# Reordering VectorE, ScalarE and TensorE work ahead of the experts in a one-core encoder layer

**Profiler page.** How to read it: one execution, slowest core, us unless ns; L and a number is a source line. 1 busy time by engine, 2 the same in 40 slices (tenths; PEclk the granted TensorE clock), 3 DMA queues, 4 the chain that set the end, 5 groups by cost and what they waited for, 6 DMA issues and landing times.

```text
span 1015.5 us, 15926 instructions
## 1 busy us (share of the span) xinstructions
PE 951.8 (94%) x5120; PEld 592.0 (58%) x5121; DVE 439.9 (43%) x1128; ACT 270.5 (27%) x561; POOL 81.4 (8%) x121
## 2 busy tenths in 40 slices
PE   6989999898899998994999999999999999999986
PEld 6878887566688985873544444444444444444442
DVE  3963223676558335377342433332233322333316
ACT  4433112867540233112211111112111121111110
POOL 0100000400002000035010000000000000000001
PEclk9999999999999999997999999999999999999997
DMA  9753223112213211248289999999999998999935
GB/s 347 260 134 120 84 83 98 59 36 80 84 34 111 91 33 66 69 162 335 68 310 421 420 421 421 421 423 421 419 423 422 422 421 345 421 422 423 422 110 219
DMA packets 55758, 255.90 MB, mean 252 GB/s; under 512 B 9312, under 2 KB 11360, under 8 KB 31136
## 3 DMA queue, kind: packets, MB, share of 16 engines
q1 hardware_dynamic: 49888, 248.60, 61.5%
q0 software_dynamic: 2752, 4.20, 1.2%
q10 hardware_dynamic: 3072, 2.46, 0.9%
HBM read 248.89 MB, written 11.34 MB: 256 GB/s over the span
## 4 chain that ended last, share of the span: by engine, by line
PE 86%; DVE 7%; ACT 3%; issue 2%; DMA 1%; POOL 1%; SPq 0%; ACTq 0%; DVEq 0%; POOLq 0%
PE PS L1830 23%; PE PS L1840 12%; PE PS L1446 9%; PE PS L1447 9%; PE PS L1448 9%; PE PS L1755 8%; PE PS L1553 2%; PE PS L1769 2%; PE PS L1569 2%; PE PS L1881 1%; PE PS L1668 1%; DVE w_lo L977 1%; PE PS L1832 1%; PE PS L1436 1%; PE PS L1656 1%
## 5 line engine op out<-in xcount | busy, mean ns | idle before, releaser
L1832 PE MATMUL PS<-units,Q 128*64 128x512 f32 x560 | 245.9, 592 | 0.0
L1830 PE MATMUL PS<-units,Q 128*64 128x512 f32 x400 | 175.9, 592 | 0.0
L1840 PE MATMUL PS<-units,Q 128*64 128x512 f32 x280 | 126.6, 596 | 5.9 <-DVE Q L1385 5.9
L1842 PE MATMUL PS<-units,Q 128*64 128x512 f32 x280 | 127.0, 598 | 0.0
L1830 PEld LDWEIGHTS PS<-units,Q 128*64 128x64 f32 x400 | 54.5, 137 | 105.8 <-issue 105.6
L1370 DVE TENSOR_TENSOR Q<-lnB,PS 64x256 f32<-64x256 f32 x70 | 26.8, 422 | 139.9 <-ACT lnB L886 139.9
L886 ACT ACTIVATE lnB<-PS 64x256 f32<-64x256 f32 x70 | 23.1, 381 | 217.5 <-PE PS L1832 217.5
L1832 PEld LDWEIGHTS PS<-units,Q 128*64 128x64 f32 x560 | 76.5, 137 | 0.0
L1840 PEld LDWEIGHTS PS<-units,Q 128*64 128x64 f32 x280 | 35.7, 136 | 68.6 <-issue 66.7
L1446 PE MATMUL PS<-aT_hi,w_hi 128*128 128x512 f32 (+1 forms) x200 | 71.4, 357 | 0.0
L1448 PE MATMUL PS<-aT_hi,w_lo 128*128 128x512 f32 (+1 forms) x200 | 71.0, 355 | 0.0
(11 more groups left out here) (263 smaller groups left out, 1644.5 us busy)
## 6 DMA issues: line engine op xcount, KB each, us to landing
units<-in_w_up SPq DMA_DIRECT2D x64, 1024.0 KB, 15.6
units<-in_w_down SPq DMA_DIRECT2D x64, 1024.0 KB, 13.5
units<-in_w_gate SPq DMA_DIRECT2D x48, 1024.0 KB, 14.5
H<-in_w_gate SPq DMA_DIRECT2D x16, 1024.0 KB, 15.1
units<-in_w_in SPq DMA_DIRECT2D x4, 2048.0 KB, 8.3
units<-in_xkv SPq DMA_DIRECT2D x3, 2048.0 KB, 14.2
units<-in_w_out SPq DMA_DIRECT2D x2, 2048.0 KB, 7.8
units<-in_xq SPq DMA_DIRECT2D x2, 2048.0 KB, 8.2
```

The source lines that it names most:

```text
L1830: nc.tensor.matmul(PS[0:HALF, s, :], xgT(u)[:, k, slots], gate[:, k, :], start=(k == 0), stop=(k == KC - 1))
L1832: last = nc.tensor.matmul(PS[HALF:P, s, :], xgT(u)[:, k, slots], up_w(u)[:, k, :], start=(k == 0), stop=(k == KC - 1))
L1840: nc.tensor.matmul(PS[0:HALF, 5 + s, :], hidT(u)[:, k, slots], down_w(u)[:, k, 0:512], start=(k == 0), stop=(k == FC - 1))
L1842: last = nc.tensor.matmul(PS[HALF:P, 5 + s, :], hidT(u)[:, k, slots], down_w(u)[:, k, 512:1024], start=(k == 0), stop=(k == FC - 1))
```

**Starting point.**

| what | value |
|---|---|
| median of three runs | 1019.38 us (1016.76 to 1019.65) |
| profiled execution | 1017.18 us, span 1015.5 us |
| TensorE busy | 951.8 us, 94% of the span |
| VectorE, ScalarE, GpSimd busy | 439.9, 270.5, 81.4 us |
| chain that ended last | TensorE 86%, VectorE 7%, ScalarE 3% |
| granted TensorE clock, mean | 0.983 |
| first matmul of the experts | 489.77 us |
| transpose of the second token tile (447.65 us) | 1.09 us, after a wait of 1.68 us for VectorE |
| transpose of the fourth token tile (462.07 us) | 1.09 us, after a wait of 0.54 us for VectorE |
| GpSimd writing `h2_lo` (444.15, 458.59, 467.28 us) | 2.37 us, 2.35 us, and 4.64 us for two |
| VectorE, routing: L1234 at 469.89 us, the same step at 473.70 us | 2.06 us, 0.19 us |
| matmuls of the first gather, start to start | 0.43 us up to 482.3 us, 0.23 us after |

**Task.**

```python
def kernel_math(x, mem, ...):
    h = layer_norm(x, ln_in_g, ln_in_b)                        # x is 512 x 1024, float32
    h = layer_norm(ALPHA * h + hybrid_mixer(h, ...), ...)      # 16 heads: 8 windowed, 8 dilated, then one output product
    h = layer_norm(ALPHA * h + memory_cross_attention(h, mem, xq, xkv, xo), ...)
    return layer_norm(ALPHA * h + hierarchical_moe(h, ...), ...)

def memory_cross_attention(h, mem, wq, wkv, wo):               # 4 heads of 256, 256 memory tokens
    q = (h @ wq).reshape(B, S, X_HEADS, X_HEAD_DIM)
    k, v = jnp.split(mem @ wkv, 2, axis=-1)
    s = jnp.einsum('bshd,bmhd->bhsm', q, k) * (X_HEAD_DIM ** -0.5)
    p = jax.nn.softmax(s, axis=-1)
    return jnp.einsum('bhsm,bmhd->bshd', p, v).reshape(B, S, D_MODEL) @ wo

def hybrid_mixer(...):                                         # the end of it
    ya = rms_norm(oa.reshape(B, S, 512), norm_a_g)             # RMS norm of each group of heads
    yb = rms_norm(ob.reshape(B, S, 512), norm_b_g)
    return jnp.concatenate([ya, yb], axis=-1) @ w_out

def hierarchical_moe(h, ...):                                  # 4 groups of 8 experts
    g_idx = lax.top_k(xt @ w_group + b_group, 1)               # best group of each token
    top_v, top_i = lax.top_k(e_sel, 2)                         # two best experts inside it
    y = y + (gate * (silu(xt @ w_gate[g, e]) * (xt @ w_up[g, e]))) @ w_down[g, e]   # over all experts
```

**Patch.** Six places are reordered. (1) Both copies of the first two `xv` products go to ScalarE, and VectorE splits the `xv1` weights ahead of two norms, and the `hT` tiles and the `qa` weights ahead of its one `xv` copy. (2) The four sums of squares of the first heads group are made one in each of four steps of the attention loop, and so are the four scalings by their RMS, three to six steps later than before. (3) In cross attention TensorE computes the values of a head between the scores of a later head and the next turn of probabilities, and VectorE copies turned probabilities ahead of the minima of a later head. (4) Only the first token tile is transposed for the router ahead of the last output product; the second follows it, and ScalarE copies it out. (5) `h2_lo` is written by VectorE, no longer by GpSimd: three tiles ahead of the routing, one while TensorE counts places. (6) Three short instructions of the routing move behind the picking of the first rows.

```diff
--- before.py
+++ after.py
@@ -41,12 +41,12 @@
 
 
 
-PLAN = [("memT", 4, "BB", None), ("xk", 8, "AD", None), ("bias", 2, "DD", None), ("xv", 2, "AD", None),
+PLAN = [("memT", 4, "BB", None), ("xk", 8, "AD", None), ("bias", 2, "DD", None), ("xv", 2, "AA", None),
         ("hT", 4, "BB", None), ("xv", 1, "A", None), ("hT", 4, "BB", None), ("xv", 1, "D", None), ("qa", 4, "AD", None), ("ka", 1, "A", None), ("va", 1, "D", None), ("qb", 4, "AD", None),
         ("kb", 4, "AD", None), ("vb", 4, "AD", None), ("yT", 4, "BB", (4, 5, 4, 5)), ("yT", 4, "BB", (6, 7, 4, 5)),
         ("mix", 7, "DD", None), ("h1T", 4, "BB", (4, 5, 6, 7)), ("mix", 1, "DD", None), ("h1T", 4, "BB", (4, 5, 6, 7)),
-        ("xq", 4, "AD", None), ("xq", 4, "AD", (4, 5, 6, 7)), ("xo", 7, "DD", None), ("h2T", 4, "AD", (5, 6, 7, 5)),
-        ("xo", 1, "DD", None), ("h2T", 2, "AA", None), ("h2T", 2, "AD", None)]
+        ("xq", 4, "AD", None), ("xq", 4, "AD", (4, 5, 6, 7)), ("xo", 7, "DD", None), ("h2T", 2, "AD", (5, 6)),
+        ("xo", 1, "DD", None), ("h2T", 2, "AA", (7, 5)), ("h2T", 2, "AA", None), ("h2T", 2, "AD", None)]
 JOBS, EVAC, BANK, _ring = {}, "", [], 0
 for _name, _n, _engines, _banks in PLAN:
     for _i in range(_n):
@@ -564,21 +564,12 @@
                 part = slice(NT * g, NT * g + NT)
                 link(nc.gpsimd.tensor_scalar(rms[:, part], ssq[:, part], 1.0 / 512, EPS, ALU.mult, ALU.add))
                 nc.gpsimd.tensor_tensor(rms[:, part], rms[:, part], half_neg[:, part], ALU.pow).then_inc(rms_ok, 1)
-            def split_h2(t):
-
-                pool.wait_ge(hi2_ok, t + 1)
-                nc.gpsimd.tensor_tensor(h2_lo[:, t, :], H[:, t, :], h2_hi[:, t, :].bitcast(F32), ALU.subtract).then_inc(lo2_ok, 1)
-
             for n in range(NT, 2 * NT):
                 layer_rstd(n)
             for t in range(NT):
-                if t == 2:
-                    split_h2(0)
                 layer_rstd(2 * NT + t)
-            for t in range(1, NT):
-                split_h2(t)
-
-            pool.wait_ge(lo2_ok, NT)
+
+            pool.wait_ge(hi2_ok, NT)
             for t in range(NT):
                 link(nc.gpsimd.memset(tile_q[32 * t:32 * t + 32, :], 1.0 * t))
             link(nc.gpsimd.iota(expert_q, [[0, 1]], base=0, channel_multiplier=1, allow_small_or_imprecise_dtypes=True))
@@ -685,9 +676,10 @@
             split_hi("xv1")
             for i in my_jobs("xv"):
                 job_copy(job_of("xv", i), xv[:, i % 2, 512 * (i // 2):512 * (i // 2) + 512], PS[:, BANK[job_of("xv", i)], :])
-                for j in range(2 * i, 2 * i + 4):
-                    tile_hi("hT", j, aT_hi)
-                if i == 0:
+                if i:
+                    for j in range(4 * i - 4, 4 * i):
+                        tile_hi("hT", j, aT_hi)
+                if i == 1:
                     split_hi("qa")
             for i in my_jobs("qa"):
                 job_copy(job_of("qa", i), flipped(qaT[:, i, :]), tiles(PS[:, BANK[job_of("qa", i)], :]), -HD ** -0.5)
@@ -754,8 +746,8 @@
                 if m == 20:
                     act.wait_ge(y_ok, 4)
                     load_norm(1, ln1_g, ln1_b)
-                    for t in range(NT):
-                        sum_squares(0, t)
+                if 20 <= m < 24:
+                    sum_squares(0, m - 20)
             for i in range(4):
                 tile_hi("yT", i, yT_hi, backwards=True)
             act.wait_ge(y_ok, 8)
@@ -831,11 +823,11 @@
                     logit_copy(0)
                     logit_copy(1)
                 if i == 6:
+                    split_h2(2)
                     logit_copy(2)
                 job_copy(job_of("h2T", i), half_tile(h2T, i),
                          PS[:, BANK[job_of("h2T", i)], :].rearrange("p (c s) -> p c s", c=4))
             logit_copy(3)
-            split_h2(2)
             split_h2(3)
 
             act.wait_ge(gexp_in, 1)
@@ -1009,18 +1001,16 @@
                 dve.wait_ge(job_done, job + 1)
                 nc.vector.scalar_tensor_tensor(biasrow[:, 512 * i:512 * i + 512], PS[0:16, BANK[job], :], -1.0,
                                                maskrow[:, 512 * i:512 * i + 512], ALU.mult, ALU.add).then_inc(evac_dve, 1)
+            split_lo("xv1")
             norm_apply(2)
             norm_apply(3)
-            split_lo("xv1")
+            for j in range(4):
+                tile_lo("hT", j, aT_hi, aT_lo)
+            split_lo("qa")
+            for j in range(4, 8):
+                tile_lo("hT", j, aT_hi, aT_lo)
             for i in my_jobs("xv"):
-                if i == 3:
-                    for j in range(4, 8):
-                        tile_lo("hT", j, aT_hi, aT_lo)
                 job_copy(job_of("xv", i), xv[:, i % 2, 512 * (i // 2):512 * (i // 2) + 512], PS[:, BANK[job_of("xv", i)], :])
-                if i == 1:
-                    for j in range(4):
-                        tile_lo("hT", j, aT_hi, aT_lo)
-                    split_lo("qa")
             dve.wait_ge(small_in, 16)
             link(nc.vector.tensor_scalar(nsink[:, :], nsink[:, :], -1.0, None, ALU.mult))
             for i in my_jobs("qa"):
@@ -1100,11 +1090,10 @@
                     sink_logits(m // 4)
                 if m >= 7 and m % 4 == 3:
                     divide(m // 4 - 1)
-                if m == 23:
+                if 26 <= m < 30:
+                    t = m - 26
                     dve.wait_ge(rms_ok, 1)
-                    for t in range(NT):
-                        nc.vector.tensor_scalar(Y[:, t, 0:512], Y[:, t, 0:512], rms[:, t:t + 1], None,
-                                                ALU.mult).then_inc(yn_ok, 1)
+                    nc.vector.tensor_scalar(Y[:, t, 0:512], Y[:, t, 0:512], rms[:, t:t + 1], None, ALU.mult).then_inc(yn_ok, 1)
             for i in range(4):
                 tile_lo("yT", i, yT_hi, yT_lo, backwards=True)
             divide(7)
@@ -1188,9 +1177,9 @@
             q_copy(7)
             split_lo("xo0")
             for h in range(XH):
+                turned(h)
                 if h + 2 < XH:
                     minima(h + 2)
-                turned(h)
                 if h >= 1:
                     o_copy(h - 1)
                 if h + 2 < XH:
@@ -1210,10 +1199,18 @@
                     dve.wait_ge(evac_dve, evacs("D", job_of("xo", i)))
                     norm(2 * NT + i - 4)
                 if i == 6:
-                    for j in range(4):
+                    for j in range(2):
                         h2_copy(j)
             for i in range(6, 8):
                 h2_copy(i)
+
+            def split_h2(t):
+
+                dve.wait_ge(hi2_ok, t + 1)
+                nc.vector.tensor_tensor(h2_lo[:, t, :], H[:, t, :], h2_hi[:, t, :].bitcast(F32), ALU.subtract).then_inc(lo2_ok, 1)
+
+            for t in range(3):
+                split_h2(t)
 
 
             over = lambda ap, n: ap.unsqueeze(2).to_broadcast([P, NT, n])
@@ -1249,9 +1246,7 @@
             link(tt(both, top1, top2, ALU.add))
             link(tt(by_group(chosen), member(both), group(gsel), ALU.mult))
             nc.vector.engine_nop().then_inc(chosen_ok, 1)
-            tt(small[:, 4, :], small[:, 3, :], small[:, 2, :], ALU.subtract).then_inc(gexp_in, 1)
-            link(stt(both, top2, 2.0, top1, ALU.mult, ALU.add))
-            link(tt(by_group(tmp), member(both), group(gsel), ALU.mult))
+            split_h2(3)
 
             dve.wait_ge(pos_done, 1)
             link(stt(es, PS[:, 5, 0:P].rearrange("p (t c) -> p t c", t=NT), 1.0, chosen, ALU.add, ALU.mult))
@@ -1271,6 +1266,9 @@
                 last.then_inc(ranked_ok, 1)
 
             pick_rows(slice(0, 2))
+            tt(small[:, 4, :], small[:, 3, :], small[:, 2, :], ALU.subtract).then_inc(gexp_in, 1)
+            link(stt(both, top2, 2.0, top1, ALU.mult, ALU.add))
+            link(tt(by_group(tmp), member(both), group(gsel), ALU.mult))
 
             counts = PS[0:1, 5, P:P + NE]
             link(nc.vector.tensor_copy(countJ[:, 0:4], counts[:, 0:4]))
@@ -1690,11 +1688,11 @@
             waits_evac(pe, job_of("xq", 7))
             turn_x(0)
             xscores(2)
+            xvalues(0)
             turn_x(1)
-            xvalues(0)
             xscores(3)
+            xvalues(1)
             turn_x(2)
-            xvalues(1)
             turn_x(3)
             xvalues(2)
             xvalues(3)
@@ -1720,9 +1718,11 @@
                 pe.wait_ge(logitT_ok, t + 1)
                 nc.tensor.transpose(PS[:, 6, NR * t:NR * t + NR], logitT[:, P * t:P * t + P], ident[0:NR, 0:NR]).then_inc(logits_done, 1)
 
-            for i in range(4):
+            for i in range(2):
                 transpose_h("h2T", i, 2)
             dense_out("xo", 7, "xo1", yT_hi, aT_lo)
+            for i in range(2, 4):
+                transpose_h("h2T", i, 2)
             pe.wait_ge(router_in, 64)
             router(0)
             router(1)
```

**Effect.** The kernel now needs 1.0% less time.

The changed kernel takes 1008.72 us (median of four runs, 1007.30 to 1009.93), the kernel before 1019.51 us beside it (1016.76 to 1019.93). The ratio is 0.9899, with a 95% interval of 0.9878 to 0.9921: between 8.1 and 12.4 us less. The profiled execution took 1008.49 us, its span is 1006.8 us where that of before is 1015.5 us. So the two traces can account for 8.7 us, and the rest of the difference of the medians, 10.8 us, lies in how executions of one kernel scatter.

A forecast was written before the change was run, and what follows sets the result against it. The prediction took TensorE to bound the kernel almost throughout. Its terms, 1.1 + 2.7 + 0.5 + 5.6 (router stage) + 1.0, made 10.9 us, so 1019.4 becomes 1008.5 us, range 1004.5 to 1013.5.

The forecast's parts named there:

- Time won ahead of the experts reaches the end: Expert stage: TensorE waits for no load and the weight stream shifts with it, so time won earlier shortens the kernel.
- Attention, 2.7 us: Attention: four squares in a row cost 1.91 us, four scalings 1.32 us; spread, they mostly fit idle time, 2.7 us.
- Routing, 4.0 us less: Router stage: without GpSimd's subtraction beside VectorE the routing chain shortens by 4.0 us; the subtraction on VectorE costs 0.4 us.
- Logits 2 us earlier: Router stage: transposes move behind TensorE's last output product, which starts 2.7 us earlier; a 0.5 us wait also goes.
- First stage, 1.1 us: Transpose at 56.36: ScalarE copies at once; the next product's bank clears near 56.3 instead of 57.4, about 1.1 us.
- Cross attention, 0.5 us: Cross attention: the 1.86 us wait shrinks to 0.6, the second head's values wait some 1.4 us; gain 0.5 us.
- Gather, 1.0 us: Gather: a wait shorter than 9.43 us, which leaves TensorE at half pace for ten matmuls, may give another 1 us.
- The rival: VectorE's four added subtractions hold up logits and picks, the weight stream keeps its old end: 1021 us; no separate chance given.

**Why the prediction was nearly right in the time, and not in all its steps.**

The forecast was 1008.5 us, in a range of 1004.5 to 1013.5 us; measured are 1008.72 us. The five terms of its sum made 10.9 us. The medians (1019.51 and 1008.72 us) differ by 10.8 us, but the two traces only by 8.7 us, so part of the closeness is luck. By stage the five terms measure 9.2 us in these traces (0.35 + 2.94 - 0.25 + 5.48 + 0.66), and the stretch ahead of the first reordering, which the change does not reach, was 0.55 us longer. In a later series the kernel before took 1017.83 us (median of seven), with which the difference would be 9.1 us. So the terms have to be judged one by one.

**Main cause.** The time went where GpSimd and VectorE ran side by side ahead of the experts. Before, GpSimd subtracted to make the low part of the normalised tokens, about 2.35 us a tile, and VectorE instructions with two operands in SBUF that came up meanwhile were held until it was done: 3.31 us instead of 1.28 us in a norm, 2.23 and 2.06 us instead of 0.2 us in the routing. With that work on VectorE the stage from the first transpose to the first expert matmul went from 44.83 to 38.69 us. That is 6.1 of the 8.7 us; attention gave 2.9 us, and the rest nearly cancels. With all the reorderings ahead of the router stage undone, the stage still takes 38.78 us, and the kernel 1011.96 us against 1017.83 us for the kernel before in the same series, 5.9 us less. With only the subtraction put back on GpSimd the stage takes 42.86 us, the kernel 1010.72 us, and long instructions are back (3.33, 3.30, 2.23 us): two norms, and one routing instruction instead of two. Of these 4.2 us, 2.9 us come ahead of the picks, where the long instructions stand; the other 1.3 us are in the gather, whose pace varies by itself (see below). The second routing instruction stays short there, some 1.9 us of the difference to the kernel before, through another part of the change: ScalarE writes the high part of the third token tile earlier, so that only one subtraction is left beside the routing. With idle subtractions added on GpSimd, for which nobody waits, VectorE instructions are stretched too (1.99 us instead of 1.29, 0.53 and 0.70 us instead of 0.17), though the time, 1008.99 us, does not show it. The moved work itself is cheap: VectorE makes a tile in 1.2 us, mostly where it waited anyway.

The Trainium skill, page "SBUF — State Buffer", section "Who interferes with whom", states that a VectorE instruction with two inputs in SBUF (the memory from which the engines read their tiles) contends with a GpSimd instruction that reads SBUF; the section "Summary: rules for kernel authors" of the same page adds that the second of the two to issue is blocked until the first finishes. The traces agree: with the subtraction back on GpSimd, an instruction that normally takes 0.17 us ended at 464.76 us when GpSimd's ended at 464.73 us, and with the idle subtractions a reduce with one input ran beside GpSimd in its usual 0.17 us.

Step by step:

- *Time won ahead of the experts reaches the end, as the weight stream shifts with TensorE.* Right: from the first expert matmul to the end it takes 525.73 us before and 525.67 us after, and 525.55 us with only the reorderings of the router stage made.
- *Attention, 2.7 us, by spreading four squares and four scalings.* Right: 2.94 us (101.32 to 98.38 us). Two waits of together 3.23 us are gone, and some tenths came back in small pieces. In five executions with the new order the stage took 98.33 to 98.54 us four times and 96.80 us once; in two with the old order 101.32 and 101.66 us.
- *Routing, 4.0 us less for the two stretched instructions and 0.4 us more for a subtraction on VectorE.* Right: from the logits to the picks it went from 10.50 to 6.99 us, 3.5 us.
- *Logits 2 us earlier, for two transposes that waited 1.68 us move behind the last output product.* The size was right, 1.97 us, the cause wrong. With the four transposes put back ahead of that product the stage takes 38.62 us, no more than changed, and the wait does not return: its origin was the norm instruction that GpSimd stretched by 2 us. With the new order and the subtraction on GpSimd the logits come after 21.03 us, against 21.72 us before and 19.75 us after. The new order, with ScalarE's and the copies' that came with it, is worth some 0.7 us while the contention lasts and nothing once it is gone; the prediction booked one cause under two names.
- *First stage, 1.1 us, for a copy and a bank that come free earlier.* The term was too large: 0.35 us in the pair of traces (20.02 to 19.67 us), and 19.46 to 19.68 us in five executions with the new order against 20.02 and 20.17 us in two with the old one. The next product does begin 0.87 us earlier, counted from the copy ahead of it (11.20 to 10.33 us), but more of it runs slowly. These are matmuls of that product, three before the change and then three after it:

```profile
58.95 0.63 PE L1447 MATMUL PS<-w_lo,memT_hi 128*128 128x512 f32 x1
59.38 0.45 PE L1448 MATMUL PS<-w_hi,memT_lo 128*128 128x512 f32 x1
59.67 0.40 PE L1446 MATMUL PS<-w_hi,memT_hi 128*128 128x512 f32 x1
```

```profile
59.45 0.63 PE L1444 MATMUL PS<-w_hi,memT_hi 128*128 128x512 f32 x1
59.88 0.59 PE L1445 MATMUL PS<-w_lo,memT_hi 128*128 128x512 f32 x1
60.30 0.40 PE L1446 MATMUL PS<-w_hi,memT_lo 128*128 128x512 f32 x1
```

  A matmul takes 0.63 us at a granted clock of 0.50, the level of 1.2 GHz (58 to 60 us after the change), and 0.40 us at 1.00, the level of 2.4 GHz (62 to 64 us). Before, transposes ran between the idle time and the product, and its sixth matmul was already quicker; after, the product itself comes straight out of 3.17 us of idle time, and eight of its matmuls are slow. The waiting had moved, not gone: the bank of the next product was still freed by VectorE behind two norms, as the prediction had said, and the clock took back most of the rest. That is read from the traces; no run varied the clock by itself.
- *Cross attention, 0.5 us.* Wrong in its sign: 27.51 to 27.76 us, and 27.76 or 27.77 us in three more executions with that order. The forecast saw the wait of 1.86 us shrink to 0.6 us (0.66 us measured) and the values of the second head wait 1.4 us for a copy queued on VectorE behind the last minima (1.47 us). Taken together these two are a loss of 0.1 us, so the gain of 0.5 us does not come out of the waits that it named. It left out two others: a wait of 1.47 us at the third turn of probabilities (394.72 us before the change), which is gone, and one that is new. With the values moved ahead, the last two turns follow each other directly, so that the second waits 0.88 us for VectorE to copy out the first, where before it waited for nothing. In sum the waits fell only from 3.33 to 3.01 us, and the rest of the stage took 24.75 us instead of 24.18 us, the most of it around the waits: without the wait of 0.88 us, the last two turns still took 1.03 and 1.12 us to the next start instead of 0.90 and 0.88 us. With VectorE's copy put ahead of the minima the same stretch takes 26.05 us, in one execution: the cause of the wait of 1.47 us at the second head's values is shown, and the new order on TensorE would have paid had VectorE's order followed it.
- *Gather, 1.0 us for fewer matmuls at half pace.* Uncertain, as it had been said, though the sum held it in full. From picking to the first expert matmul it went from 12.61 to 11.95 us, 0.66 us. Behind the same wait of 6.03 us for the routing, the gather and what follows it up to that matmul took 11.01, 11.20, 11.25 and 11.99 us in four executions, against 11.87 us behind 9.43 us before; 7, 8, 8 and 12 of its matmuls took more than 0.5 us, against 11. So the shorter wait alone does not bring the gain, and it is not one to count on.

The rival, that the added work on VectorE holds up logits and picks and the time ends at 1021 us, did not come: three of the four subtractions cost VectorE 3.48 us in one piece behind the last copy, where it had been waiting 2.77 us for TensorE before. It takes up the logits 0.66 us after TensorE's last transpose of them, instead of 0.10 us.

**What to carry to other kernels.**

Where one instruction takes several times as long as its twins, look first at what the other engine of the pair VectorE and GpSimd runs at that moment: here 2 us a time vanished by giving 1.2 us of work to the busier engine. Before two improvements in one stage are added up, ask whether the wait that one removes was made by what the other removes. And when TensorE's order is changed, go through the queue of the engine that frees its banks with the new order in hand; here one copy behind an instruction that waits for a later product cost 1.7 us in cross attention and turned a gain into a loss.

**What the runs showed of the hardware that was not expected.**

The stretch of a VectorE instruction beside GpSimd went with the length of the single GpSimd instruction, not with the work in total: beside instructions of 2.35 us it lost 2 us, beside twice as many of 1.1 us, added as idle work, only 0.4 to 0.7 us. Those read other operands too, so the length is the likely reason, by the ends that fall together (463.51 us on VectorE, 463.47 us on GpSimd), and not one shown by itself. GpSimd lost as well: with the subtraction back on GpSimd, two in a row took 5.65 us where a VectorE norm instruction fell between them; in the kernel before two took 4.64 us beside short instructions.

The granted clock differs between executions at the same place with the same instructions. At the start of attention, behind a wait of 1.87 us, it fell in the changed kernel and in five other traced executions, that of the kernel before among them, and it did not in the kernel with the subtraction back on GpSimd, whose instructions up to there are the same as the changed kernel's. A line gives the stretch, its length, the busy time and the number of instructions of TensorE, its weight loads, VectorE, ScalarE and GpSimd, then the granted clock, the DMA share and GB/s. The changed kernel:

```profile
180.00:184.00 4.00, 2.24 (x18) 1.55 (x18) 1.87 (x7) 4.00 (x13) 2.55 (x2) 0.90 0.42 167
184.00:188.00 4.00, 4.00 (x26) 2.69 (x25) 1.48 (x6) 2.10 (x8) 2.12 (x2) 0.68 0.00 0
```

The kernel with the subtraction back on GpSimd:

```profile
180.00:184.00 4.00, 2.31 (x21) 1.68 (x22) 1.92 (x8) 3.94 (x13) 2.54 (x2) 1.00 0.38 148
184.00:188.00 4.00, 4.00 (x42) 2.61 (x39) 2.75 (x10) 3.09 (x10) 2.55 (x2) 1.00 0.00 0
```

TensorE got through 26 matmuls in the second stretch at a mean clock of 0.68, and through 42 at full clock; attention took 98.38 us and 96.80 us. What decides it no run shows. The executions of one kernel lie up to 3 us apart; how much of that is of this kind is open too, as each kernel was traced once. A difference of 1 us is better read from the stage in the trace, beside its granted clock, than from the times.
